# Latent attention inputs: norm factors moved into evictions, tables and the exponent, in one written order with the convolution

### Which function is being tuned?

```python
def mla_qkv(u, q_norm, w_uq, kv_norm, w_ukv, q_g, k_g, rope_cs=None):
    cq = u[..., :Q_LORA]                      # 384
    ckv = u[..., Q_LORA:Q_LORA + KV_LORA]     # 256
    kr = u[..., Q_LORA + KV_LORA:MLA_IN]      # 32, shared by the heads
    q = (rms_norm_2(cq, q_norm) @ w_uq).reshape(B, T, MLA_HEADS, MLA_QK)
    kv = (rms_norm_2(ckv, kv_norm) @ w_ukv).reshape(B, T, MLA_HEADS, MLA_NOPE + MLA_V)
    k_nope, v = kv[..., :MLA_NOPE], kv[..., MLA_NOPE:]
    k = jnp.concatenate([k_nope, jnp.broadcast_to(kr[:, :, None, :], ...)], -1)
    q = rms_norm_2(q, q_g)
    k = rms_norm_2(k, k_g)
    # with tables: the last 32 features of q and k are rotated
    return q, k, v

def conformer_conv(u, dw_w, dw_b, ln_g, ln_b):
    a, gate = jnp.split(u, 2, -1)
    h = a * jax.nn.sigmoid(gate)
    h = depthwise_conv(h, dw_w) + dw_b
    return jax.nn.silu(layer_norm(h, ln_g, ln_b))
```

### What was edited?

The norms' factors are no longer multiplied into the rows on VectorE. The low-rank factors become the scale of the evictions of the projections, the head gains the scale of the evictions of the transposes (for the rotated features they are multiplied into the rotation tables), and the factor of q the scale of the exponent; that of k is multiplied in as k is put together. Squares are taken on ScalarE, tile by tile, behind the evictions. The low-rank weights and constants are loaded at the start of the layer. The generators' alternation is replaced by one written order of both lines. The last steps of the convolution's norm (the reciprocal, the products, Silu) run between units of the attention. The attention's semaphores are shared by both attentions, with a base for each. The diff is cut to its core:

```diff
+def taps_on_vector(core, h, taps, cols, outT):
+    dve, link = core.nc.vector, core.link_v
+    core.settle(dve)
+    for k in range(CONV_K):
...
+        dve.wait_ge(link.sem, link.n)
+        yield
...
+def blocks_on_tensor(core, C, h, taps, cols, outT, diag):
+    pe, act = nc.tensor, nc.scalar
+    diag_made, diag_used = Signal(nc, "diagonals_made"), Signal(nc, "diagonals_used")
+    def diagonals(n):
+        if n >= 2:
+            act.wait_ge(diag_used.sem, n - 1)
+        for k in range(n * TAPS_OF_BLOCK, min(CONV_K, (n + 1) * TAPS_OF_BLOCK)):
+            ins = act.activation(diag[:, n % 2, k % TAPS_OF_BLOCK, :], C["ident"][:, :], ACT.Copy, scale=taps[:, 0, k:k + 1])
+        ins.then_inc(diag_made.sem, diag_made.one())
+    core.settle(act)
+    core.settle(pe)
+    diagonals(0)
+    diagonals(1)
+    yield
+    for n in range(CONV_BLOCKS):
+        pe.wait_ge(diag_made.sem, n + 1)
+        for k in range(n * TAPS_OF_BLOCK, min(CONV_K, (n + 1) * TAPS_OF_BLOCK)):
+            for j, (a, b, m) in enumerate(CONV_SPANS):
+                ins = pe.matmul(core.bank[j][:, :m], diag[:, n % 2, k % TAPS_OF_BLOCK, :], h[:, 0, a + k:a + k + m],
+                                start=k == 0, stop=k == CONV_K - 1)
+        ins.then_inc(diag_used.sem, diag_used.one())
+        if n + 2 < CONV_BLOCKS:
+            diagonals(n + 2)
+        yield
+    act.wait_ge(diag_used.sem, CONV_BLOCKS)
+    for j, (a, b, m) in enumerate(CONV_SPANS):
+        ins = act.activation(outT[:, 0, b:b + m], core.bank[j][:, :m], ACT.Identity, bias=cols[:, 0, 0:1])
+    ins.then_inc(core.step.sem, core.step.one())
...
+def convolution_norm(core, C, h, cols, outT, stat, tail):
...
+    nc.tensor.wait_ge(core.link_v.sem, core.link_v.n)
+    total(lambda c, i: outT[:, c, CONV_SPANS[i][1]:CONV_SPANS[i][1] + CONV_SPANS[i][2]], 1.0 / CONV_CH, 0.0)
+    core.settle(dve)
+    dve.tensor_tensor(outT, outT, mid(stat, CT), ALU.subtract).then_inc(step.sem, step.one())
+    sq = h[:, :, 0:ALLTOK]
+    act.wait_ge(step.sem, step.n)
+    act.activation(sq, outT, ACT.Square).then_inc(step.sem, step.one())
+    yield
+    total(lambda c, i: sq[:, c, CONV_SPANS[i][1]:CONV_SPANS[i][1] + CONV_SPANS[i][2]], 1.0 / CONV_CH, EPS)
+    yield
+    act.wait_ge(core.emptied_v.sem, core.emptied_v.n)
+    act.activation(stat, stat, ACT.Sqrt).then_inc(tail.sem, tail.one())
+    yield
+    dve.wait_ge(tail.sem, tail.n)
+    for a in range(0, ALLTOK, 2 * P):
+        dve.reciprocal(stat[:, a:a + 2 * P], stat[:, a:a + 2 * P]).then_inc(tail.sem, tail.one())
+        yield
+    dve.wait_ge(tail.sem, tail.n)
+    for c in range(CT):
+        dve.tensor_tensor(outT[:, c, :], outT[:, c, :], stat, ALU.mult).then_inc(tail.sem, tail.one())
+        yield
+    act.wait_ge(tail.sem, tail.n)
+    for c in range(CT):
+        act.activation(outT[:, c, :], outT[:, c, :], ACT.Silu, scale=cols[:, 1, c:c + 1], bias=cols[:, 2, c:c + 1]) \
+            .then_inc(tail.sem, tail.one())
...
+        minus = scales(n)[1] if scales else -1.0
         if len(parts) == 1:
-            ins = dve.tensor_scalar(low[:, n % 2:n % 2 + 1], top[:, n % 2, 0:1], -1.0, None, ALU.mult)
+            ins = dve.tensor_scalar(low[:, n % 2:n % 2 + 1], top[:, n % 2, 0:1], minus, None, ALU.mult)
...
-            ins = act.activation(dst, src, ACT.Exp, bias=low[:, n % 2:n % 2 + 1])
+            ins = act.activation(dst, src, ACT.Exp, bias=low[:, n % 2:n % 2 + 1], scale=scales(n)[0] if scales else 1.0)
...
+        if between:
+            between(n)
...
+def latent_constants(core, I, gains, head_cols, rope_gains, tables, w_q, w_kv, landed):
+    load_columns(core, gains[:, 0:QL // P], I["mla_q_norm_2"], 0, QL // P, landed)
+    load_columns(core, gains[:, QL // P:], I["mla_kv_norm_2"], 0, KVL // P, landed)
+    for j, name in enumerate(("mla_q_g_2", "mla_k_g_2")):
+        core.load(head_cols[0:NOPE, j:j + 1], dram(I[name], 0, [[1, NOPE], [1, 1]]), landed)
+        load_rows(core, rope_gains[:, j, :], I[name], NOPE, ROPE, landed)
+    for j in range(2):
+        core.load(tables[:, j, :, :], I["rope"][j].rearrange("(t p) r -> p t r", p=P), landed)
+    weight_load(w_q, I["mla_w_uq_2"][0], QL // P, 0, MH * MQK)(nc.sync).then_inc(landed.sem, landed.sixteen())
+    weight_load(w_kv, I["mla_w_ukv_2"][0], KVL // P, 0, MH * (NOPE + MV))(nc.sync) \
+        .then_inc(landed.sem, landed.sixteen())
...
+    def squares(x, out):
+        act.wait_ge(s.sem, s.n)
+        scalar(act.activation(junk[:, :x.shape[1]], x, ACT.Square, accum_out=out))
+    convolve_on_tensor(1)
+    act.wait_ge(landed.sem, landed.n)
+    dve.wait_ge(landed.sem, landed.n)
+    vector(dve.memset(head_cols[NOPE:MQK, :], 1.0))
+    for j in range(2):
+        vector(dve.tensor_tensor(turning[:, j, 0], tables[:, 0], mid(rope_gains[:, j, :], NT), ALU.mult))
+        for lo, other in PAIRS:
+            vector(dve.tensor_tensor(turning[:, j, 1, :, lo:lo + quarter], tables[:, 1, :, lo:lo + quarter],
+                                     mid(rope_gains[:, j, other:other + quarter], NT), ALU.mult))
+    tables_made = v.n
+    convolve(15)
+    groups, um_at = itertools.count(), core.emptied_s.n
+    def beside_um():
+        t = next(groups) - NX
+        if t >= 0:
+            act.wait_ge(core.emptied_s.sem, um_at + t + 1)
+            squares(um[:, t, 0:QL], sums[:, 0, t:t + 1])
+    project(beside_um)
+    um_taken = core.emptied_s.n
+    qT, kT, full, kv, cqT, ckvT = room()
+    act.wait_ge(core.emptied_s.sem, um_taken)
+    for t in range(NX):
+        squares(um[:, t, QL:QL + KVL], sums[:, 1, t:t + 1])
+    low_squared = s.n
+    def turned(first, kt, xT, taken):
...
+        def take(e, i, bank):
+            k, a, b = jobs[i]
+            return e.activation(xT[:, k, a * P:b * P], bank[:, :(b - a) * P], ACT.Copy,
+                                scale=gains[:, first + k:first + k + 1])
...
+    cq_turned = turned(0, KQ, cqT, um_at + NX)
+    ckv_turned = turned(KQ, KK, ckvT, um_taken)
+    dve.wait_ge(s.sem, low_squared)
+    for j, n in ((0, QL), (1, KVL)):
+        vector(dve.tensor_scalar(sums[:, j, :], sums[:, j, :], 1.0 / n, EPS, ALU.mult, ALU.add))
+    act.wait_ge(v.sem, v.n)
+    scalar(act.activation(sums[:, :, :], sums[:, :, :], ACT.Sqrt))
+    dve.wait_ge(s.sem, s.n)
+    vector(dve.reciprocal(sums[:, :, :], sums[:, :, :]))
+    act.wait_ge(v.sem, v.n)
+    def projected(w_sb, xT, kt, widths, dst, of, ready, between):
...
+            return e.activation(to, src, ACT.Copy, scale=sums[:, of, t:t + 1])
...
+    def squares_of_q(t):
+        scalar(act.activation(q_squares[:, t, :], rows_of[:, t, :], ACT.Square))
+        q_squared.append(s.n)
+    def squares_of_k(t):
+        scalar(act.activation(k_squares[:, t], kv[:, t, :, 0:NOPE], ACT.Square))
+        k_squared.append(s.n)
+    projected(w[0], cqT, KQ, ((0, BANK), (BANK, MH * MQK - BANK)), lambda t, c0, n: rows_of[:, t, c0:c0 + n], 0, cq_turned,
+              squares_of_q)
+    q_taken = core.emptied_s.n
+    per = NOPE + MV
+    projected(w[1], ckvT, KK, ((0, BANK), (BANK, BANK)),
+              lambda t, c0, n: kv[:, t, c0 // per:(c0 + n) // per, 0:per], 1, ckv_turned, squares_of_k)
+    for t in range(NX):
+        squares(um[:, t, QL + KVL:], kr_sums[:, t:t + 1])
+    kr_squared = s.n
+    vector(dve.memset(kv[:, :, :, per:], 1.0))
+    k_of = um[:, 0:NT, QL + KVL:]
+    k_turned = um[:, 0:NT, KVL:KVL + ROPE]
+    dve.wait_ge(core.emptied_s.sem, ckv_turned)
+    dve.wait_ge(v.sem, tables_made)
+    for lo, other in PAIRS:
+        vector(dve.tensor_tensor(k_turned[:, :, lo:lo + quarter], k_of[:, :, other:other + quarter],
+                                 turning[:, 1, 1, :, lo:lo + quarter], ALU.mult))
+    vector(dve.tensor_tensor(kr[:, 0:NT], k_of, turning[:, 1, 0], ALU.mult))
+    vector(dve.tensor_tensor(kr[:, NT:], um[:, NT:, QL + KVL:], mid(rope_gains[:, 1, :], NX - NT), ALU.mult))
+    dve.wait_ge(v.sem, v.n)
+    vector(dve.tensor_tensor(kr[:, 0:NT], kr[:, 0:NT], k_turned, ALU.add))
+    convolve(6)
+    for a in (0, NX // 2):
+        dve.wait_ge(s.sem, q_squared[a + NX // 2 - 1])
+        vector(dve.tensor_reduce(root_q[:, a * MH:(a + NX // 2) * MH],
+                                 q_squares[:, a:a + NX // 2, :].rearrange("p t n -> p (t n)").rearrange("p (g n) -> p g n", n=MQK),
+                                 AX.X, ALU.add))
+    q_of = full[:, 0:NT, :, NOPE:]
+    q_turned = um[:, 0:NT, 0:MH * ROPE].rearrange("p t (h n) -> p t h n", n=ROPE)
+    dve.wait_ge(core.emptied_s.sem, q_taken)
+    for lo, other in PAIRS:
+        vector(dve.tensor_tensor(q_turned[:, :, :, lo:lo + quarter], q_of[:, :, :, other:other + quarter],
+                                 within_tiles(turning[:, 0, 1, :, lo:lo + quarter], MH), ALU.mult))
+    dve.wait_ge(v.sem, v.n)
+    vector(dve.tensor_tensor(q_of, q_of, within_tiles(turning[:, 0, 0], MH), ALU.mult))
+    last = flat[:, NT * MH:, NOPE:]
+    vector(dve.tensor_tensor(last, last, mid(rope_gains[:, 0, :], (NX - NT) * MH), ALU.mult))
```

(131 more changed lines are left out.)

245 lines of the change are left out of this document (110 added, 135 removed).

### What does the profiler show before the change?

One profiled execution on the slowest core, in us unless ns is written; L12 is line 12 of the kernel. 1 busy time (PEld: TensorE's weight loads), 2 busy tenths in 40 slices (PEclk: granted clock), 3 DMA queues, 4 the chain that ended last, 5 costly groups with the idle time before them and its releaser, 6 DMA issues. The chain is left out here.

```text
span 4085.6 us, 51161 instructions
## 1 busy us (share of the span) xinstructions
PE 3426.8 (84%) x21652; PEld 1980.6 (48%) x21652; DVE 1174.2 (29%) x2250; ACT 652.5 (16%) x1211; POOL 323.5 (8%) x463
## 2 busy tenths in 40 slices
PE   6999998999977987599599999697677899587776
PEld 3767476575423544478333333356666437332222
DVE  2314222323321175572300000233444325310000
ACT  1105012121011112341100000213212013110000
POOL 0000000000000000000111111105543000000000
PEclk9999999999978999799699999798778799799999
DMA  3110223424542000002699998410102201499999
GB/s 127 68 62 33 77 83 104 157 87 159 178 173 78 28 9 22 31 1 81 223 399 393 396 396 317 147 47 12 22 17 66 86 5 66 183 355 403 403 401 357
DMA packets 276407, 638.53 MB, mean 156 GB/s; under 512 B 64068, under 2 KB 127252, under 8 KB 268886
## 3 DMA queue, kind: packets, MB, share of 16 engines
q1 hardware_dynamic: 266134, 612.20, 40.3%
q0 software_dynamic: 10048, 23.07, 2.5%
HBM read 594.18 MB, written 41.05 MB: 155 GB/s over the span
## 5 line engine op out<-in xcount | busy, mean ns | idle before, releaser
L385 PE MATMUL bank<-weights_l,hT_l 128*128 128x256 f32 (+3 forms) x1552 | 478.4, 475 | 11.5 <-ACT values_l L315 4.4
L385 PEld LDWEIGHTS bank<-weights_l,hT_l 128*128 128x128 f32 (+1 forms) x1552 | 334.4, 221 | 151.4 <-issue 75.6
L1825 PE MATMUL bank<-expert_weights_l,expert_tokensT_l 128*32 128x512 f32 x3072 | 338.3, 596 | 11.8 <-DMA expert_weights_l<-in_moe_w 10.2
L2030 PE MATMUL bank<-expert_weights_l,expert_tokensT_l 128*64 128x512 f32 x1024 | 244.4, 625 | 80.1 <-DMA expert_weights_l<-in_moe_w 79.0
L380 PE MATMUL bank<-hT_l,weights_l 128*128 128x512 f32 (+1 forms) x832 | 287.8, 508 | 0.8 <-DVE padded_l L2711 0.8
L380 PEld LDWEIGHTS bank<-hT_l,weights_l 128*128 128x128 f32 x832 | 160.3, 194 | 126.4 <-issue 116.1
L1825 PEld LDWEIGHTS bank<-expert_weights_l,expert_tokensT_l 128*32 128x32 f32 x3072 | 106.4, 110 | 229.7 <-issue 228.8
L1699 POOL DMA_INDIRECT expert_rows_l<-normed_rows,row_numbers_l x16 | 15.4, 960 | 2415.3 <-DMA row_numbers_l<-selected_rows 2411.1
L1306 PE MATMUL bank<-hT_l,gate_weights_r 128*128 128x512 f32 x384 | 198.7, 645 | 5.2 <-ACT gate_rows_r L1313 4.6
L2030 PEld LDWEIGHTS bank<-expert_weights_l,expert_tokensT_l 128*64 128x64 f32 x1024 | 80.6, 142 | 233.4 <-issue 180.2
L1860 PE MATMUL bank<-expert_weights_l,rows 128*32 128x512 f32 x1536 | 167.8, 592 | 0.9 <-ACT rows L1900 0.9
(11 more groups left out here) (491 smaller groups left out, 4630.1 us busy)
## 6 DMA issues: line engine op xcount, KB each, us to landing
expert_weights_l<-in_moe_w SPq DMA_DIRECT2D x192, 2048.0 KB, 25.1
ada_weights_r<-in_ada_w SPq DMA_DIRECT2D x48, 1024.0 KB, 5.0
weights_l<-in_w_in SPq DMA_DIRECT2D x9, 2048.0 KB, 7.8
weights_l<-in_w_in SPq DMA_DIRECT2D x15, 1024.0 KB, 5.1
gate_weights_r<-in_w_in SPq DMA_DIRECT2D x24, 512.0 KB, 5.4
weights_l<-in_od_w_in SPq DMA_DIRECT2D x7, 1024.0 KB, 5.6
gate<-gate_rows_r SPq DMA_DIRECT2D x24, 256.0 KB, 5.4
weights_l<-in_ev_w_in SPq DMA_DIRECT2D x3, 2048.0 KB, 7.8
```

What stands on the lines that cost most here:

```text
L385: ins = pe.matmul(bank[r:r + x.shape[1], :n], x, w_sb[:, k, :n], start=k == 0, stop=k == kt - 1)
L1825: return pe.matmul(bank[q * STRIP:(q + 1) * STRIP, :], xs[:, k, e, g * STRIP:(g + 1) * STRIP], w[:, j, h * HALF:(h + 1) * HALF], start=k = ...
L2030: ins = pe.matmul(bank[h * S:h * S + S, :], rows(k), ring[r][:, k % DEEP, h * HALF:(h + 1) * HALF], start=k == 0, stop=k == KT - 1)
```

### What were the times without the change?

| what | value |
|---|---|
| median of 3 runs | 4086.71 us (4083.95 to 4089.13) |
| profiled execution: its own time | 4087.32 us |
| profiled execution: span | 4085.6 us |
| granted TensorE clock, mean | 0.916 |
| TensorE matmul busy | 3426.8 us (84%) |
| VectorE busy | 1174.2 us (29%) |
| ScalarE busy | 652.5 us (16%) |
| convolution taps 2 to 31 on VectorE, 180 instructions | 97.9 us |

### What was predicted before the run?

The stretch was taken as bound by TensorE and VectorE taking turns, with TensorE the bound afterwards. 165 us of work plus waits of 5, 12, 8 and 7 gave 197; 4087 - 65 + 6 = 4028, rounded to 4030 us, range 4008 to 4052.

### Did it help?

Faster: a run takes 1.3% less time than it did.

The changed kernel takes 4032.22 us (median of 4 runs, 4025.03 to 4037.95) where the kernel before takes 4086.73: a ratio of 0.9866, 95% interval 0.9846 to 0.9886, so 55 us less. The profiled execution took 4027.73 us with a span of 4026.0 us, 59.6 us less than the span before.

| part of the span | before, us | after, us | difference |
|---|---|---|---|
| up to the end of the convolution's gate product | 1432.5 | 1430.9 | -1.6 |
| from there to the first score matmul (the stretch) | 262.2 | 189.6 | -72.6 |
| from there to the output projection (the attention) | 143.6 | 159.8 | +16.2 |
| the rest | 2247.3 | 2245.7 | -1.6 |

A forecast was written before the change was run, and what follows sets the result against it.

The forecast's parts named there:

- TensorE becomes the bound of the stretch: Gate product to first score matmul: TensorE's work of about 165 us bounds it, 197 us with waits, 65 less than 262.
- the slices that it names: TensorE's slices of the stretch at 0.54 to 0.75 clock: at full clock its work is about 165 us.
- VectorE was put at 128 us: VectorE in the stretch: about 128 us busy after the removals, down from 171.0.
- 31 taps at 3.3 us: VectorE's convolution taps in the stretch, counted as 101 of its 128 us.
- Five us for the low-rank rows: TensorE in the stretch: 5 us of wait on top of 165 for the turn to the transposed low-rank rows.
- 12 behind the convolution's norm: Stretch: 12 us for k's transposes behind the mean, the subtraction and the square of the convolution norm.
- 8 for the gate rows: Stretch: 8 us for the load of the gate rows, which stays ahead of the first scores.
- 7 for other handovers: Stretch: 7 us on top of TensorE's 165 for all other handovers.
- The norm inside the attention costs 6 us: Attention: reciprocal, four products, four Silu and two table loads moved in, mostly hidden; 6 us added.
- the factor in the exponent: Attention: factors moved into evictions and the exponent, which ACT runs anyhow; no cost counted.
- The sum: Whole kernel: 4087 - 65 + 6 = 4028, rounded up to 4030 us.
- The way to slower: ACT and VectorE block each other, TensorE's waits stay near 86 us, attention 12 us more: about 4099; slower 0.03.

### Why was the prediction right, and where one term of it was not?

**The main cause.** The kernel is 55 us faster (0.9866, interval 0.9846 to 0.9886) because in the making of the latent inputs TensorE no longer takes turns with VectorE: its time without a matmul between the convolution's gate product and the first scores fell from 85.7 to 20.2 us, and the same matmuls took 7.1 us less at a granted clock of 0.96 instead of 0.84. That stretch lost 72.6 us; the attention took 16.2 us back. Two things made the gain. Leaving the factor products, the rotation and the Silu out of the kernel before, in its old order, shortened the stretch by 31.7 us. The remaining 41 us came with the written order and the form of its parts: VectorE is busy 133 us in that run and 128 in the changed kernel, but the stretch is 230 us there and 190 here. How those 41 us divide is settled only in part: with the low-rank factors on the rows again the stretch is 8.5 us longer, with the whole convolution ahead 5.3, and with k's norm behind q's transposes besides another 3.4, 17 us together. The shares hold for this sequence of steps alone: in the written order the head products cost nothing when they are put back. The other 24 us weren't taken apart: the squares tile by tile behind the evictions, the early loads, the variance of the convolution behind k's transposes, and fewer waits between the two lines.

**TensorE becomes the bound of the stretch: right.** The forecast put its work at 165 us and the stretch at 197; they were 169.3 and 189.6. The 165 don't follow from the slices that it names: they hold 14.6 us of matmuls at 0.75 and 0.54 of the clock, which at full clock would save 4 us and give about 172 (an estimate from these rows). VectorE was put at 128 us and was busy 128.0; 31 taps at 3.3 us are 102 us and not the 101 written there, and took 101.3. That VectorE has slack was shown by putting four products of 4.95 us back: the stretch stayed at 189.6 us.

**The waits on top: right in kind, too many.** Five us for the low-rank rows were 3.8; 12 behind the convolution's norm were 7.4; 8 for the gate rows were 7.6; 7 for other handovers were 0.9. Together 32 us were forecast and 20 came, which TensorE's 4 us more of work took back in part.

**The norm inside the attention costs 6 us: this step failed.** The attention took 16.2 us more. The forecast looked at VectorE, which had room (93.5 of 136 us busy), and counted TensorE's slack, but it was above all ScalarE that stopped the pipeline: four Silu in one piece with a table load on each side are 6.4 us in which no exponent runs, TensorE stood still for 4.6 us, and then ran at a granted clock of 0.57 for 16 us. Issuing that norm ahead of the attention instead brought the attention from 159.8 to 148.5 us and left the stretch at 189.7; the time was 4025.84 us where the kernel before took 4091.84 (0.9833, interval 0.9816 to 0.9849). So the place inside the attention costs 11.3 of the 16.2 us. The same matmuls, compared in the two traces, put 1.3 us of these ahead of the Silu, where VectorE does the reciprocals and products, 4.8 on the pause of TensorE, and 5.3 on the slow matmuls behind it.

Ahead of the attention the norm isn't free either. The reciprocals lie in the wait of 7.7 us for the gate rows, but the Silu runs behind the first scores and holds the first exponent for some 1.5 us (7.4 us behind the first score matmul instead of 5.8). That is a part of the other 4.9 us. Another 2.7 come evenly over the later units: from one and the same group of score matmuls to the output projection the attention takes 99.6 us with the norm in it or ahead of it, and 97.0 in the kernel before. These are put down to the factor of q, which is now a column: the exponents take 90 ns more each (777 for 687 ns, 559 for 469), and the negated maximum that each waits for 60 ns more. That was read from the traces; no run tested it alone. The last 0.7 us aren't placed. The forecast had taken the factor in the exponent as free.

**The sum: the two errors cancelled.** The forecast was 65 us off the stretch and 6 onto the attention, 59 in all; the profile shows 72.6 and 16.2, 56.4 in all, and 3.2 in parts that the change doesn't touch. The time of 4032 us lies 2 us from the 4030 that were forecast, and that is closer than the terms deserve.

**The way to slower: did not happen.** The forecast's case for 4099 us had the engines block each other in the written order so that TensorE's waits stay near 86 us; they were 20.

### What carries over to other kernels?

What a VectorE instruction is worth is decided by what its engine's order holds next to it. Four products of 4.95 us cost under 0.1 us of the stretch in one order, 10.1 in another and 10.0 in the old one, so ask of each whether a matmul waits behind it before you spend effort on taking it out. When work is moved into a pipeline of three engines, look at each of the three, not at the one with the most instructions: two table loads and four Silu in one piece on ScalarE cost most of 11.3 us between the units, while ahead of them, beside a wait for a load that exists anyhow, they cost some 1.5. Smaller pieces were not tried. And a factor that moves into a later instruction isn't quite free: 80 exponents with a column for a scale took 90 ns more each.

### What did the runs show of the hardware?

A pause of 4.6 us of TensorE in the attention was followed by 16 us at a mean granted clock of 0.57, though the engine was busy 14.8 of them; in the 20 us behind that it was 1.00 again. From the first matmul behind the pause to the group that ran at full speed again 15.5 us went by; with the norm issued ahead of the attention, and no pause, the same matmuls took 10.2 (the granted clock was 1.00 from 1640 to 1700 us there). So the slow piece cost 5.3 us, more than the pause. Behind the wait of 10.2 us that the low-rank factors on the rows made, the granted clock was 0.53, and 30 transposes took 6.38 us; in the changed kernel, which waits 3.5 us in the middle of them, it was 1.00, and they took 4.23.
